# The skip products D x of the scan: made by VectorE at the end of a chunk step, or by GpSimd beside it

**Trace summary.** How to read it: one execution, slowest core, us unless ns; L and a number is a source line. 1 busy time by engine, 2 the same in 40 slices (tenths; PEclk the granted TensorE clock), 3 DMA queues, 4 the chain that set the end, 5 groups by cost and what they waited for, 6 DMA issues and landing times.

```text
span 3173.6 us, 44921 instructions; the slowest of 8 cores (3161.0 to 3173.6 us)
## 1 busy us (share of the span) xinstructions
PE 2559.3 (81%) x16709; PEld 1362.9 (43%) x17006; DVE 1169.9 (37%) x1624; ACT 1014.9 (32%) x1307; POOL 533.8 (17%) x542
## 2 busy tenths in 40 slices
PE   1576787887599978799977668788889998789996
PEld 0233344444255533355533334344444554334553
DVE  0344348873233022332123342688533301223312
ACT  0433356641222032422033344556413202233201
POOL 1000054421112200012200002543101220000110
PEclk9788899999799989899988889999998999999998
DMA  9222251113889950289942222411146996024662
GB/s 177 29 33 28 37 84 65 51 38 54 96 96 118 114 106 1 27 105 113 145 72 37 30 27 47 74 64 51 41 53 84 117 120 113 1 27 49 63 62 73
DMA packets 415664, 215.90 MB, mean 68 GB/s; under 512 B 189792, under 2 KB 395744, under 8 KB 415456
## 3 DMA queue, kind: packets, MB, share of 16 engines
q0 software_dynamic: 391840, 151.28, 44.0%
q1 hardware_dynamic: 23616, 61.74, 5.6%
HBM read 332.78 MB, written 31.46 MB: 115 GB/s over the span
## 4 chain that ended last, share of the span: by engine, by line
PE 70%; ACT 10%; issue 8%; DVE 7%; DMA 3%; DVEq 0%; ACTq 0%; another core or an unknown queue 0%; POOL 0%; POOLq 0%; SPq 0%
PE pa L430 66%; PE pm L430 5%; DVE arena L1120 4%; DMA arena<-ada_w 2%; DVE arena L1117 2%; ACT arena L848 2%; ACT arena L859 2%; ACT arena L978 2%; ACT arena L1057 1%; ACT arena L838 1%; DMA arena<-ssd_w_out 1%; DVE arena L1176 1%; ACT arena L853 0%; ACT arena L851 0%; DVE arena L1331 0%
## 5 line engine op out<-in xcount | busy, mean ns | idle before, releaser
L430 PE MATMUL pa<-arena 128*128 128x512 bf16 (+4 forms) x14135 | 2377.0, 326 | 266.0 <-DVE arena L1120 95.8
L430 PEld LDWEIGHTS pa<-arena 128*128 128x128 bf16 (+1 forms) x14426 | 1246.6, 101 | 1378.8 <-issue 547.6
L1120 DVE TENSOR_TENSOR arena<-arena 128x512 bf16<-128x512 bf16 (+5 forms) x568 | 419.1, 747 | 533.6 <-ACT arena L882 391.2
L430 PE MATMUL pm<-arena 128*128 128x2 bf16 (+3 forms) x2574 | 230.7, 216 | 324.6 <-ACT arena L838 157.0
L1117 DVE SCALAR_TENSOR_TENSOR arena<-pa,arena 128x1279 f32<-128x1279 f32 (+2 forms) x160 | 202.4, 1281 | 755.0 <-PE pa L430 505.0
L848 ACT ACTIVATE arena<-arena 128x1280 bf16<-128x1280 f32 x72 | 86.5, 1260 | 803.4 <-PE pa L430 799.1
L430 PEld LDWEIGHTS pm<-arena 128*128 128x128 bf16 x2580 | 127.1, 100 | 407.8 <-issue 377.2
L882 ACT ACTIVATE arena<-pa 128x1280 f32<-128x1280 f32 x128 | 158.4, 1237 | 412.1 <-PE pa L430 412.1
L1057 ACT ACTIVATE arena<-pa 128x512 bf16<-128x512 f32 x320 | 190.7, 597 | 248.9 <-PE pa L430 219.4
L1120 DVE TENSOR_TENSOR arena<-pa,arena 128x512 bf16<-128x512 f32 (+2 forms) x304 | 196.1, 645 | 147.2 <-PE pa L430 146.6
L1117 DVE SCALAR_TENSOR_TENSOR arena<-arena 128x256 f32<-128x256 f32 (+3 forms) x210 | 173.7, 878 | 171.0 <-ACT arena L853 105.0
(11 more groups left out here) (36 smaller groups left out, 285.1 us busy)
## 6 DMA issues: line engine op xcount, KB each, us to landing
arena<-mlp_w POOLq DMA_DIRECT2D x128, 512.0 KB, 10.3
arena<-ada_w POOLq DMA_DIRECT2D x96, 512.0 KB, 9.4
st_out<-arena SPq DMA_DIRECT2D x80, 256.0 KB, 2.0
arena<-ssd_w_in POOLq DMA_DIRECT2D x32, 512.0 KB, 5.9
arena<-xT SPq DMA_DIRECT2D x16, 640.0 KB, 8.0
arena<-ssd_w_out POOLq DMA_DIRECT2D x16, 512.0 KB, 12.8
arena<-dftA SPq DMA_DIRECT2D x16, 512.0 KB, 7.0
x_spill<-arena SPq DMA_DIRECT2D x8, 640.0 KB, 7.6
```

Source lines behind the costliest of these rows:

```text
L430: return pe.matmul(out, lhsT, rhs, start=start, stop=stop, skip_group_check=True)
L1120: return dve.tensor_tensor(out=out, in0=in0, in1=in1, op=op)
```

**Timings so far.**

| what | value |
|---|---|
| median of 3 runs | 3176.97 us |
| the profiled execution's own time | 3175.51 us |
| its span on the slowest core | 3173.6 us |
| busy: TensorE, VectorE, ScalarE, GpSimd | 2559.3, 1169.9, 1014.9, 533.8 us |
| xD products (L395, GpSimd) | 80 of 1051 ns, 84.1 us |
| weigh products (L367, GpSimd) | 160 of 1056 ns, 167.9 us |
| chain that ended last, TensorE / ScalarE / issue / VectorE | 70% / 10% / 8% / 7% |

**Reference program.**

```python
def ssd_mixer(h, ...):
    ...
    y_f, hf = ssd_scan(xs, dt[:, :, 0], A[0], Bm, Cm, h0_f)
    y_b, hb = ssd_scan(jnp.flip(xs, 1), ...)
    y = y_f + jnp.flip(y_b, 1) + d_skip[:, None] * xs
    y = y.reshape(b, L, D_INNER) * jax.nn.silu(z)
    return rmsnorm(y, norm_w) @ w_out, hf, hb
```

**Modification.** The product for step y leaves GpSimd's list. VectorE makes that of step 0 ahead of the loop and that of step y+1 as the last operation of step y, behind `scale_before(y+1, 1)`. `tt` is `dve.tensor_tensor`; the operands are the same (x in bf16, D in float32, result in bf16), and so are the two buffers.

```diff
                 for y in range(40):
                     g, k = y // 10, y % 10
-                    if y >= 2:
-                        pool.wait_ge(S["xDm"], at("xDm", j, y - 2))
-                    else:
-
-                        pool.wait_ge(S["zz"], at("zz", j, 15))
-                    pool.tensor_tensor(out=h8(xD[y % 2]), in0=h8(x_tm[g][:, k, :]),
-                                       in1=d_bc[:, g * 8:(g + 1) * 8].unsqueeze(2).to_broadcast([128, 8, 64]),
-                                       op=ALU.mult).then_inc(S["xD"], tick("xD", j, y))
                     if g < 3:
                         weigh(g + 1, k)
...
+                def skip(y):
+
+                    g, k = y // 10, y % 10
+                    if y >= 2:
+                        dve.wait_ge(S["xDm"], at("xDm", j, y - 2))
+                    tt(h8(xD[y % 2]), h8(x_tm[g][:, k, :]), d_bc[:, g * 8:(g + 1) * 8].unsqueeze(2).to_broadcast([128, 8, 64]),
+                       ALU.mult).then_inc(S["xD"], tick("xD", j, y))
...
                 dve.wait_ge(S["zz"], at("zz", j, 15))
+                skip(0)
                 mix(0)
...
                         if q == 3 and y < 39:
                             scale_before(y + 1, 1)
+                            skip(y + 1)
```

**Forecast.** The scan step is bound by the chain of handoffs between VectorE and TensorE, not either's busy time. 78 steps of about 1.25 us make 98 us, less 20 us returned: 78 us slower, 3255 us, range 3215 to 3285.

**After the run.** Change in run time: +2.9%.

| | before | after |
|---|---|---|
| median of 3 runs | 3176.97 us | 3269.46 us (3268.08 to 3272.51) |
| span, slowest core | 3173.6 us | 3266.5 us |
| busy: TensorE, VectorE, ScalarE, GpSimd | 2559.3, 1169.9, 1014.9, 533.8 us | 2616.6, 1196.8, 1016.3, 450.2 us |
| share of VectorE in the chain that ended last | 7% | 8% |

The ratio is 1.0293, 95% interval [1.0263, 1.0323]: slower by 92.5 us in the medians. Ratios, and runs that are named one by one, leave out executions in which the cores of a die ran at a lower granted clock than the others.

A forecast was written before the change was run, and what follows sets the result against it.

The forecast's parts named there:

- The mechanism: In the scan's VectorE-to-TensorE handoff, the xD product, then y_open and y_within, join the chain: about 1.25 us a step.
- The product's term: xD(y+1) behind scale_before(y+1, 1) on VectorE lengthens the handoff to TensorE by 0.63 us a step.
- The matmuls' term: y_open and y_within, eight of 22 matmuls that ran inside TensorE's wait, come behind it: 0.62 us a step.
- The 20 us that were to come back: VectorE's norm weights, no longer slowed by GpSimd's xD product, get back about 0.8 us in 24 steps: 20 us.
- The rival: GpSimd's slowing of VectorE lies on the chain every step; 30 and 25 us return, leaving 3220 us; within 2%: 0.25.

**Why the prediction was right, and which terms were off.**

It forecast 3255 us, 78 us slower; the kernel became 92.5 us slower. The two scans alone grew by 93.6 us.

**The mechanism was right and is the main cause.** The prediction said that the product and eight matmuls would come to stand where the chain passes from VectorE to TensorE, for 1.25 us a step. A plain chunk step went from 6.93 to 8.09 us, 1.16 us more. The strongest evidence: with the product still on VectorE but made earlier in the step, ahead of the handoff, the kernel took 3169.37 us, 0.9967 of before. VectorE's busy time rose there by 14 us only, as GpSimd's product no longer slowed its mixes, and the scans did not grow even by these. So neither VectorE's 80 products nor their taking from GpSimd is the cause; the place is.

**The product's term, 0.63 us a step, held.** VectorE's piece of the chain went from 0.69 us to 1.28 us, 0.59 us more. With the product made behind scale_before by VectorE, but not needed by TensorE, a plain step grew by 0.33 us and the kernel by 12 us, and that with GpSimd's product still running beside it.

**The matmuls' term, 0.62 us a step, was a little large.** It was taken as eight of 22 matmuls of 1.72 us. The chain shows 0.57 us, the same as when y_open was made to wait for scale_before with no work moved; that kernel took 3209.86 and 3214.60 us, 32.5 us over before. About half of the growth of a plain step is thus the in-order queue of TensorE: work that had run inside a wait came to stand behind it.

**The 20 us that were to come back were counted in too many steps.** The prediction took 0.8 us off VectorE's norm weights in each of 24 steps. Where GpSimd's xD product had run beside them it was right: the four operations went from 2.70 to 1.92 us. But that was so in ten of the 24 steps. Over both scans the 64 operations with 512 columns went from 33.8 to 26.0 us, and the 32 with 256 columns stayed at 9.3 us, so 7.8 us of VectorE came back. Of the ten chunk steps that this shortens, six grew by 0.30 to 0.37 us and four by 0.80 to 0.82 us in place of 1.16 us (where the clock held), 6.3 us less in all.

**A term was missing: TensorE's clock.** On core 6 the granted clock fell 17 times in the two scans, where it had fallen 3 times. TensorE now waits 1.72 us at the end of a plain step, where it waited 0.66 us, and 2.46 us in a step with norm weights. Nine of the 17 falls came behind a wait of 2.46 or 2.47 us, seven behind one of 1.71 or 1.72 us; behind 2.46 us the clock stood at 0.50 (1.2 of 2.4 GHz) in the 3 us that were read. The Trainium skill says in "TensorE: Matmul & The Clock Gate", section "HAM oscillation — how this bites in real kernels", that waits between blocks of matmuls can put the clock back each time. Its case is longer waits, for DMA; in this trace the falls came behind waits of 1.71 to 2.47 us for VectorE, though not behind each of them. The same step took 8.09 us on cores whose clock held and 8.86 to 8.92 us on cores with a fall. Summed this way the falls cost core 6 17.2 us, against 2.2 us before: 15 us more, about 1 us for each fall. This compares cores within one execution and is an estimate; no run changed the clock alone.

**That 78 us came so near is in part luck.** Without falls of the clock the steps grew by an estimated 79 us. The prediction's two terms for them were both too large and nearly cancel: 98 us where 78 steps of 1.16 us would make 90.5, and 20 us back where about 11 came back, 6.3 of them in the ten steps above and the rest in steps that also grew by less than 1.16 us, for reasons not read. The 15 us of the clock were not in the sum; 79 and 15 are the 93.6 us that the scans grew by, within 1 us.

**The rival did not hold.** It had GpSimd's slowing of a mix on the chain in every step, for a time of 3220 us. The mix did become shorter, but the plain steps grew by the 1.16 us of the two pieces, with no such return in them.

For the relief the product need not leave GpSimd: with GpSimd making all of them and y_open only delayed, the norm weights fell from 588 to 466 ns too. What mattered was that its product no longer ran beside them.

**What to carry to other kernels.**

Before an operation moves to another engine, look at what that engine's next result releases, and at what stands ahead of the released work in the receiver's queue. Here one operation of 0.6 us at the handoff cost 1.16 us in a plain step, and the same operation a few places earlier cost nothing. Count a relief only in the steps where the two operations run at the same time and where the relieved engine ends the wait (ten of 24 here), and look at what the longer wait does to TensorE's clock.

**What the runs showed of the hardware.**

A GpSimd product holds up some VectorE operations for most of its length and others not at all. A mix that began 0.22 us behind a product of 1.05 us took 1.11 us and ended 0.28 us after it, where one alone took 0.41 us. Four norm weights of 512 columns took 1.92 us beside one product and 2.70 us beside two. But scale_before, with one input in PSUM, took 0.68 us with or without a product beside it. The Trainium skill states this in "SBUF — State Buffer", section "Who interferes with whom": VectorE operations with two SBUF inputs contend with a GpSimd operation that reads SBUF, and those with at most one, outside the two-port modes, do not. The rows of the mix and of scale_before agree on both.

TensorE's granted clock fell in these scans behind nine of ten waits of 2.46 us and behind seven of 40 waits of 1.72 us (core 6 after), and then stood at about 0.50 for the 3 us read although the matmuls ran on without a gap. A plain step with a fall took 0.8 us longer than the same step on a core without one.
